# Feed-forward: which engine subtracts the rounded parts of x's seven blocks

**Profile.** One profiled execution on the slowest core, in us unless ns is written; L12 is line 12 of the kernel. 1 busy time (PEld: TensorE's weight loads), 2 busy tenths in 40 slices (PEclk: granted clock), 3 DMA queues, 4 the chain that ended last, 5 costly groups with the idle time before them and its releaser, 6 DMA issues.

```text
span 3080.6 us, 45081 instructions
## 1 busy us (share of the span) xinstructions
PE 3040.4 (99%) x19070; PEld 2599.9 (84%) x19070; DVE 1978.4 (64%) x2723; ACT 1490.6 (48%) x2068; POOL 150.0 (5%) x158
## 2 busy tenths in 40 slices
PE   9999999999999999999999999999999999999999
PEld 7999887888789998989887788789998886888777
DVE  8667439854575765858447855566674568554774
ACT  5444436553453444435335653443344657454673
POOL 0000000300000000000000200000000006000150
PEclk9999999999999999999999999999999999999999
DMA  4232321132122322232322123122322220232202
GB/s 159 97 115 98 115 74 64 43 124 82 69 96 89 111 97 101 97 104 104 107 83 69 56 83 109 55 96 89 111 97 105 86 92 29 76 102 89 82 31 87
DMA packets 49544, 275.27 MB, mean 89 GB/s; under 512 B 5312, under 2 KB 8896, under 8 KB 26304
## 3 DMA queue, kind: packets, MB, share of 16 engines
q1 hardware_dynamic: 49344, 272.40, 25.4%
HBM read 270.28 MB, written 2.10 MB: 88 GB/s over the span
## 4 chain that ended last, share of the span: by engine, by line
PE 89%; DVE 6%; ACT 2%; issue 2%; DMA 0%; SPq 0%; DVEq 0%; POOL 0%; ACTq 0%; POOLq 0%
PE banks L346 59%; PE banks L3363 20%; PE banks L2612 1%; PE banks L2653 1%; ACT weights L2993 1%; PE banks L1682 1%; PE banks L1832 1%; DVE weights L3041 1%; PE banks L1648 0%; DVE x_blocks_lo L3609 0%; PE banks L1668 0%; PE banks L3746 0%; ACT slab_hi L314 0%; PE banks L1845 0%; DVE weights_turned L3062 0%
## 5 line engine op out<-in xcount | busy, mean ns | idle before, releaser
L314 ACT ACTIVATE slab_hi<-slab_raw 128x2048 fp32r<-128x2048 f32 (+2 forms) x210 | 357.3, 1702 | 639.4 <-PE banks L346 613.5
L346 PE MATMUL banks<-x_hi,slab_hi 128*128 128x512 f32 x1536 | 607.3, 395 | 1.7 <-DVE x_lo L433 1.2
L346 PE MATMUL banks<-x_hi,slab_lo 128*128 128x512 f32 x1536 | 598.4, 390 | 0.0
L346 PE MATMUL banks<-x_lo,slab_hi 128*128 128x512 f32 x1536 | 598.3, 390 | 0.0
L321 DVE TENSOR_TENSOR slab_lo<-slab_raw,slab_hi 128x2048 fp32r<-128x2048 f32 (+2 forms) x206 | 416.6, 2022 | 189.1 <-ACT slab_hi L314 188.9
L346 PE MATMUL banks<-hidden_parts,slab_hi 128*128 128x512 f32 x1280 | 394.5, 389 | 0.0
L3363 PE MATMUL banks<-x_blocks_hi,x_area_parts 128*128 128x256 f32 x1616 | 372.9, 280 | 0.0
L346 PEld LDWEIGHTS banks<-x_hi,slab_hi 128*128 128x128 f32 x1536 | 288.4, 188 | 69.0 <-issue 8.9
L346 PEld LDWEIGHTS banks<-x_lo,slab_hi 128*128 128x128 f32 x1536 | 288.5, 188 | 61.1 <-issue 2.9
L346 PEld LDWEIGHTS banks<-x_hi,slab_lo 128*128 128x128 f32 x1536 | 288.4, 188 | 60.6
L3363 PE MATMUL banks<-x_blocks_hi,slab_lo 128*128 128x256 f32 x1024 | 285.9, 279 | 0.0
(11 more groups left out here) (453 smaller groups left out, 5434.3 us busy)
## 6 DMA issues: line engine op xcount, KB each, us to landing
slab_raw<-slabs SPq DMA_DIRECT2D x195, 1024.0 KB, 4.8
slab_raw<-slabs SPq DMA_DIRECT2D x64, 704.0 KB, 4.1
slab_raw<-slabs SPq DMA_DIRECT2D x16, 640.0 KB, 3.9
h<-xT SPq DMA_DIRECT2D x8, 256.0 KB, 5.9
memory<-memT SPq DMA_DIRECT2D x2, 1024.0 KB, 5.7
out<-h SPq DMA_DIRECT2D x7, 256.0 KB, 5.0
constants<-con SPq DMA_DIRECT2D x1, 1284.5 KB, 9.9
slab_raw<-slabs SPq DMA_DIRECT2D x4, 256.0 KB, 5.1
```

Of the source, the lines that this page charges most:

```text
L314: self.nc.scalar.activation(self.wh[:, g % self.HIGHS, 0:w], self.raw[:, g % self.RAWS, 0:w], ACT.Copy).then_inc(self.hi_ready, 1)
L346: mm = self.nc.tensor.matmul(out, left[a], right[c], start=start and n == 0, stop=stop and n == 2)
```

**Old kernel.**

| what | us |
|---|---|
| time, median of 3 runs (lowest, highest) | 3082.64 (3081.99, 3083.34) |
| the profiled execution's own time | 3082.35 |
| its span in the profile | 3080.6 |
| TensorE matmul busy | 3040.4 (99%) |
| VectorE busy | 1978.4 (64%) |
| ScalarE busy | 1490.6 (48%) |
| GpSimd busy | 150.0 (5%) |
| TensorE busy between 880 and 900 | 20.00 |
| TensorE busy between 900 and 920 | 17.98 |
| TensorE busy between 920 and 940 | 20.00 |
| VectorE busy between 900 and 920 | 17.88 |
| GpSimd busy between 900 and 920 | 0.00 |

**Reference program.**

```python
def swiglu_ffn(x, w_in, w_out):
    gate, up = jnp.split(x @ w_in, 2, axis=-1)
    return (jax.nn.silu(gate) * up) @ w_out

for l in range(DEPTH):
    h = h + 0.5 * swiglu_ffn(rms_norm(h, ffn1_norm[l]), ffn1_w_in[l], ffn1_w_out[l])
    ...
    h = h + 0.5 * swiglu_ffn(rms_norm(h, ffn2_norm[l]), ffn2_w_in[l], ffn2_w_out[l])
```

**Patch.** The low parts of the seven blocks are made by GpSimd, in the order in which ScalarE makes the high parts. GpSimd waits for each high part, and for all six steps that form the blocks (the low parts are written over the blocks). The seven subtractions are taken out of VectorE's program, where they stood in slabs 3 and 4. TensorE waits, as before, for all seven low parts at the first slab of seven products.

```diff
     def gpsimd(self, pool):
         for side in self.sides:
             side.gpsimd(pool)
+        for u, n in ((self.A11, 1), (self.A12, 2), (self.S4, 3), (self.S3, 4), (self.S1, 5), (self.S2, 6), (self.A22, 7)):
+            pool.wait_ge(*self.x_hi.at(n))
+            pool.wait_ge(*self.x_made.at(6))
+            self.k.nc.gpsimd.tensor_tensor(self.bl[:, u], self.bx[:, u], self.bh[:, u].bitcast(F32), ALU.subtract) \
+                .then_inc(self.x_lo.sem, 1)
...
-        rest = {(3, 0): ((self.A11, 1), (self.S3, 4)), (3, 1): ((self.S1, 5), (self.S2, 6)),
-                (4, 1): ((self.A12, 2), (self.S4, 3), (self.A22, 7))}
-        for u, n in rest.get((s, part), ()):
-            dve.wait_ge(*self.x_hi.at(n))
-            dve.wait_ge(*self.x_made.at(6))
-            nc.vector.tensor_tensor(self.bl[:, u], self.bx[:, u], self.bh[:, u].bitcast(F32), ALU.subtract) \
-                .then_inc(self.x_lo.sem, 1)
```

**Outcome.**

| what | before | after |
|---|---|---|
| time, median of 6 runs, us | 3082.99 | 3096.84 |
| lowest to highest | 3081.62 to 3087.79 | 3096.43 to 3097.26 |
| span of the profiled execution | 3080.6 | 3095.0 |

What follows compares the result with a forecast made beforehand. TensorE was taken to bound the kernel; 1.5 us less waiting in each of four feed-forwards, 6 us in all, should reach the end. Forecast 3076.5 us, between 3074.5 and 3080.0.

Steps and rivals of the forecast that it cites:

- TensorE waits 2.1 us in each feed-forward: At the first slab done with seven products: 0.9 us for ScalarE's seed, 1.2 for VectorE's join, as VectorE is behind.
- taking the work off VectorE gives 4 x 1.5 = 6 us: Last plain slab's second evacuation starts 1.5 us earlier in each of four feed-forwards; about 0.6 us of waiting stays.
- GpSimd takes about 17.8 us for the seven: Seven 128x1024 subtractions at about 2.5 us, from about 885.9 to near 903.7, 2 us before TensorE wants them.
- the work on GpSimd leaves VectorE alone: In the feed-forward, unsaid: the moved subtractions were priced on GpSimd only, with no cost to VectorE's other instructions.
- the way to slower is GpSimd: GpSimd's subtractions stretch to 3.8 us, ending at 912.6; TensorE waits 6.7 us, kernel about 3101 us; chance of slower 0.10.

**Why the prediction was wrong.**

It forecast 3076.5 us (3074.5 to 3080.0), slightly faster; measured was 3096.84, beyond its range and on the other side.

- **That TensorE waits 2.1 us in each feed-forward at the step to the seven products, 0.9 us for ScalarE's seed (a copy of one PSUM bank into another) and 1.2 us for VectorE's join (a sum of two products), because VectorE is late: right.** With the subtractions gone from VectorE and nearly gone from GpSimd (128x32 of each 128x1024 left), the seed's wait vanished and 0.7 us of the join's was left, where 0.6 was forecast.
- **That taking the work off VectorE gives 4 x 1.5 = 6 us: nearly right in itself.** That kernel took 3078.65 us beside 3083.46 of the kernel before, 4.8 us less, and TensorE's waits in its trace are shorter by 4 x 1.4 us.
- **That GpSimd takes about 17.8 us for the seven and is done 2 us before TensorE wants them: nearly.** It took 20.7 us in the second feed-forward, from 886.34 to 907.06, and no wait of TensorE is for it. (The forecast let it start at 885.9, where VectorE had begun its first subtraction; that was VectorE's second, the first had begun at 884.78.)
- **That the work on GpSimd leaves VectorE alone: wrong, and this step failed.** It stood in the sum unsaid: the subtractions were priced on GpSimd alone, and the only cost thought of was that GpSimd might be late. In fact VectorE's instructions with both inputs in SBUF stood still until a GpSimd subtraction that was under way had ended. A product of 128x512 took 2.88 us in place of 0.68.
- **That the way to slower is GpSimd, stretched by half, with TensorE waiting for it, some 3101 us: near the measured time by luck.** GpSimd's subtractions were stretched too, from an estimated 2.5 to 3.0 us, by a fifth, but TensorE waited for none of them; what made it wait was VectorE.

The main cause of the 14 us is this blocking. In the second feed-forward VectorE's instructions were about 9.2 us longer (0.37 for the slab's low part, 2.2 for the product, 1.42 for the hidden low part, 5.18 for three sums), more than the 7 x 1.217 = 8.5 us taken from it. The 5.18 us fall where there is no slack, between the evacuations of the last two plain slabs, in place of the 3.48 us of subtractions that stood there before. In the kernel before, the product and the first of the sums in that feed-forward took 0.68 us each:

```profile
889.25 0.68 DVE L3515 TENSOR_TENSOR hidden<-hidden 128x512 f32<-128x512 f32 x1
...
895.66 0.68 DVE L3558 TENSOR_TENSOR first_sums<-slab_raw 128x512 f32<-128x512 f32 x1
```

From the first sum to the next evacuation, the kernel with GpSimd's work cut away needs 9.18 us, the kernel before 11.21 (895.66 to 906.87), the changed one 14.36 (900.41 to 914.77). Its 3.15 us over the kernel before agree with what TensorE lost in the second feed-forward (3.1). They are 5.18 - 3.48 = 1.7 us, and the rest are mostly waits for ScalarE's rounded parts (0.70 and 0.26 us), which the subtractions had filled before.

That it is GpSimd's reading, two runs on the kernel before show. With 14 subtractions of 128x512 added on GpSimd in each feed-forward, which nobody needs, the kernel took 3124.41 us in place of 3083.46. With 32 memsets added in their place, GpSimd busy for 18.69 us there, it took 3083.3, and VectorE's lengths were those of before. That the wait is for the end of a GpSimd instruction is shown by the changed kernel with its GpSimd subtractions cut into halves: the product's 2.88 us became 1.77. That kernel still took 3097.11 us. More of VectorE's instructions then met one (nine in place of six), so the four feed-forwards lost 11.7 us in place of 14.4, and the profiled execution lost 3.1 us more in another stage, where the granted clock averaged 0.59 and 0.72 (1790 to 1800), after TensorE had been busy for 4.5 to 4.7 us of each 5.

The Trainium skill states this rule in "SBUF — State Buffer", section "Who interferes with whom": "A DVE instruction with two SBUF inputs contends with a GpSimd instruction that reads SBUF", not with one that only writes; by the same section this is an exclusive lock, and the order of issue decides which of the two is held. The traces agree: a product of 0.68 us took 2.88 beside the reads, 1.77 beside instructions half as long, and no instruction was longer beside the memsets. Evacuations, with one input in PSUM, kept their 0.68 to 0.69 us beside the reads.

A rival to be put aside is TensorE's clock. After the change the granted clock fell to the lower of its two levels (1.2 GHz) for a short while in the first, third and fourth feed-forward, after TensorE had waited. Windows of the third (us, busy times and counts, then the granted clock):

```profile
1260.00:1265.00 5.00, 3.68 (x28) 3.16 (x26) 4.60 (x5) 2.02 (x2) 0.00 (x0) 1.00 0.59 210
1265.00:1270.00 5.00, 2.55 (x15) 2.46 (x14) 4.33 (x7) 2.41 (x5) 0.00 (x0) 0.80 0.01 3
1270.00:1275.00 5.00, 5.00 (x39) 5.00 (x39) 3.49 (x5) 2.95 (x6) 0.00 (x0) 0.86 0.00 0
```

That is 5 x 0.20 + 5 x 0.14 = 1.7 us of matmul time there. But the second feed-forward kept 1.00 throughout and lost 3.1 us (7.98 - 4.87), the third 3.15 (11.13 - 7.98) and the fourth 3.30 (14.43 - 11.13): where matmuls ran at the lower level, the join's wait of 1.2 us was not there, as TensorE came to it later. In the third and the fourth the clock changes the split of the loss and hardly its size. How much of the first one's 4.87 us is the clock's was not isolated; its waits were 2.6 and 2.4 us.

**What to carry to other kernels.**

Before moving work to GpSimd because it is idle, look at what VectorE does in that stretch. If its instructions take two inputs from SBUF and the GpSimd instructions read SBUF, each of VectorE's can be held until the GpSimd instruction under way has ended; here the move cost VectorE more (9.2 us in the second feed-forward) than the work it took away (8.5). Such a wait is hidden in the profile as VectorE's own busy time: compare the length of the same line beside and away from GpSimd's work. VectorE's evacuations with an input in PSUM went on unchanged beside GpSimd's subtractions, and so did all of VectorE's instructions beside GpSimd's memsets.

**What the runs showed of the hardware that was not expected.**

- VectorE's busy time grew by 7.9 us when 34.1 us of instructions were taken from it: an instruction that is held counts as busy from its start.
- The blocking goes both ways. GpSimd's 128x1024 subtractions took 2407 to 4456 ns, with a median of 2848, in one and the same program:

```profile
L3316 POOL TENSOR_TENSOR x_blocks_lo<-x_blocks,x_blocks_hi x28: 2407/2848/4456, 52.6 to 2086.9; 128x1024 fp32r<-128x1024 f32 x28
```

- Halving GpSimd's instructions halved each wait but not the loss: the four feed-forwards lost 11.7 us in place of 14.4, for the two engines met more often and GpSimd's share lasted 23.09 us in place of 20.72. The median time was no better (3097.11 beside 3096.84 us); in the profiled execution 3.1 us were lost in another stage, at a lower clock.
